# Last norm of a decoder layer: row loads issued inside the experts' block, and another operation for the offset

**Profiler page.** The page is one execution under the profiler, slowest core; times in us unless marked ns, Lnnn a source line. Parts: engine busy times, 40 slices in busy tenths (PEclk is TensorE's granted clock), DMA queues, the critical chain, the costliest instruction groups (busy, mean ns, idle before and its releaser), DMA issues. The chain is left out here.

```text
span 2467.7 us, 35055 instructions
## 1 busy us (share of the span) xinstructions
PE 2191.5 (89%) x12092; PEld 1879.6 (76%) x12093; DVE 1460.8 (59%) x1925; ACT 1208.8 (49%) x1595; POOL 830.4 (34%) x728
## 2 busy tenths in 40 slices
PE   4999999996899999996999848999999999999960
PEld 4788788885777777775788747888888888888850
DVE  6322322332788888885766465666566686675428
ACT  5322211011788888886433305555456575565423
POOL 1222122220666666663665301222222221222216
PEclk9999999998999999998999858999999999999985
DMA  4332321112533333303344247788688898896535
GB/s 162 120 113 110 111 69 43 43 42 66 163 95 75 78 78 77 78 8 92 104 158 148 98 166 247 260 289 286 214 285 290 300 387 284 312 362 206 149 94 244
DMA packets 170983, 401.34 MB, mean 163 GB/s; under 512 B 9744, under 2 KB 42512, under 8 KB 166800
## 3 DMA queue, kind: packets, MB, share of 16 engines
q1 hardware_dynamic: 151136, 332.45, 38.9%
q0 software_dynamic: 17712, 64.50, 10.4%
q10 hardware_dynamic: 2048, 3.29, 0.4%
HBM read 315.26 MB, written 84.93 MB: 162 GB/s over the span
## 5 line engine op out<-in xcount | busy, mean ns | idle before, releaser
L511 PE MATMUL p_proj_ps<-p_h_tr,p_w_hi 128*128 128x512 f32 x1536 | 478.6, 393 | 1.6 <-DVE p_qk_out L403 1.6
L1571 DVE TENSOR_TENSOR e_w_lo<-w_raw,e_w_hi 128x1024 fp32r<-128x1024 f32 x384 | 446.5, 1219 | 42.4 <-ACT e_w_hi L1535 41.3
L709 POOL TENSOR_TENSOR a_share<-a_share,a_left 128x512 f32<-128x512 f32 (+2 forms) x320 | 331.8, 1041 | 206.7 <-DVE a_left L774 198.4
L1535 ACT CAST e_w_hi<-w_raw 128x2048 fp32r<-128x2048 f32 x192 | 355.8, 1906 | 33.9 <-DMA w_raw<-w_down_in 33.8
L511 PEld LDWEIGHTS p_proj_ps<-p_h_tr,p_w_hi 128*128 128x128 f32 x1536 | 285.4, 188 | 59.2 <-issue 2.3
L511 PE MATMUL p_proj_ps<-p_h_tr,p_w_lo 128*128 128x512 f32 x768 | 299.2, 390 | 0.0
L1629 PE MATMUL e_half_ps<-e_w_hi,e_tok_tr 128*128 128x256 f32 x1536 | 280.6, 281 | 0.0
L1629 PE MATMUL e_gate_ps<-e_w_hi,e_tok_tr 128*128 128x512 f32 x768 | 250.5, 397 | 7.0 <-DVE e_tok_tr L1576 7.0
L774 DVE TENSOR_TENSOR_SCAN a_left<-a_keep,a_left,a_zero_ps 128x513 f32<-128x513 f32 x192 | 239.9, 1269 | 26.5 <-ACT a_keep L755 26.5
L1629 PE MATMUL e_out_ps<-e_w_hi,e_hid_tr 128*128 128x512 f32 x768 | 252.9, 400 | 0.0
L1629 PEld LDWEIGHTS e_half_ps<-e_w_hi,e_tok_tr 128*128 128x128 f32 x1536 | 239.1, 188 | 2.2
(11 more groups left out here) (229 smaller groups left out, 4198.3 us busy)
## 6 DMA issues: line engine op xcount, KB each, us to landing
w_raw<-w_gate_in SPq DMA_DIRECT2D x32, 2048.0 KB, 10.4
w_raw<-w_up_in SPq DMA_DIRECT2D x32, 2048.0 KB, 13.6
w_raw<-w_down_in SPq DMA_DIRECT2D x32, 2048.0 KB, 13.3
qk_scratch<-p_qk_out SPq DMA_DIRECT2D x32, 512.0 KB, 2.9
p_w_raw<-w_in_in POOLq DMA_DIRECT2D x25, 512.0 KB, 4.3
p_region<-x_in SPq DMA_DIRECT2D x16, 512.0 KB, 4.3
v_scratch<-p_region SPq DMA_DIRECT2D x32, 256.0 KB, 2.9
a_keys<-qk_scratch SPq DMA_DIRECT2D x16, 512.0 KB, 10.5
```

What stands on the lines that cost most here:

```text
L511: last = pe.matmul(proj_ps[tg][:], w[parity][:, k, :], h[:, k, tg * BANK:(tg + 1) * BANK], start=n == 0, stop=n == len(terms) - 1)
L709: pool.tensor_tensor(share_now, share_now, left[n % E_BUFS][:, i, after], ALU.mult).then_inc(weighted, 1)
L1535: act.copy(part(hi[w], h), part(raw[w][buffer], h)).then_inc(hi_ready[w], 1)
L1571: dve.tensor_tensor(quarter(lo[w], q), quarter(raw[w][0 if w == down else parity], q), quarter(hi[w], q).bitcast(F32), ALU.subtract).then_ ...
```

**Timings so far.**

| what | value |
|---|---|
| median of 3 | 2472.1 us (2470.55 to 2472.15) |
| the profiled execution's own time | 2469.88 us |
| its span | 2467.7 us |
| VectorE busy in the whole span | 1460.8 us (59%) |
| GpSimd busy in the whole span | 830.4 us (34%) |
| combine starts (first issue of a row load) | 2397.03 us |

**Reference program.**

```python
def layer_norm(x, g, b):
    mu = jnp.mean(xf, axis=-1, keepdims=True)
    var = jnp.mean(jnp.square(xf - mu), axis=-1, keepdims=True)
    y = (xf - mu) * lax.rsqrt(var + LN_EPS) * g + b
...
    h = layer_norm(DEEPNORM_ALPHA * h + mix, ln_mix_g[l], ln_mix_b[l])
    ffn = moe(h.reshape(bsz * s, d), router_w, router_b, w_gate[l], w_up[l], w_down[l])
    h = layer_norm(DEEPNORM_ALPHA * h + ffn, ln_ffn_g[l], ln_ffn_b[l])
```

**Change tried.** The row loads of the last norm, and the loads of its gain and shift, are issued by SyncE inside the experts' block, into the buffers of the raw weights. The rows wait until GpSimd has seen the last addition land. `combine` moves into the scope of these buffers, so that the scope's clearing and barrier come after it. The offset, minus mean times reciprocal of the deviation, is made by `tensor_scalar` with a pointer scalar in place of `scalar_tensor_tensor`.

```diff
--- before.py
+++ after.py
@@ -581,6 +581,13 @@
                 walk(pe, attn, conv_piece)
 
 
+def sum_rows(raw, t):
+
+
+    n, place = t // 4, t % 4
+    return raw[n // 2][n % 2][:, 2 * place:2 * place + 2, :].rearrange("p k n -> p (k n)")
+
+
 def attend(nc, const, w_raw, w_landed, w_out, qk_dram, v_dram, mixed_dram, h1_dram, sum_dram):
 
 
@@ -1383,7 +1390,7 @@
 
 
 def experts(nc, const, raw, raw_landed, first_block, more_blocks, slots, shares, tokens, block_slots, gathered,
-            w_gate, w_up, w_down, h1_dram, sum_dram):
+            w_gate, w_up, w_down, h1_dram, sum_dram, ln_g, ln_b, rows_landed, params_landed):
 
 
 
@@ -1421,6 +1428,7 @@
         gate_made, up_made = m.sem("e_gate_made"), m.sem("e_up_made")
         gated_ready, hidden_ready = m.sem("e_gated_ready"), m.sem("e_hidden_ready")
         hid_turned, hid_hi_ready, hid_ready = m.sem("e_hid_turned"), m.sem("e_hid_hi_ready"), m.sem("e_hid_ready")
+        sums_ready = m.sem("e_sums_ready")
         down_made, result_ready, result_sent = m.sem("e_down_made"), m.sem("e_result_ready"), m.sem("e_result_sent")
         passed = [m.sem(f"e_passed{i}") for i in range(3)]
         gate, up, down = range(3)
@@ -1486,6 +1494,14 @@
                         next_of(2 * pair + parity, parity, True)
                 sp.wait_ge(lo_ready[down], 4 * (EXPERTS - 2) + 4)
                 load(down, EXPERTS - 1, 0)
+
+                for w in (gate, up, down):
+                    sp.wait_ge(lo_ready[w], 4 * EXPERTS)
+                load_row(sp, raw[down][0][:, 0, :], ln_g, params_landed)
+                load_row(sp, raw[down][0][:, 1, :], ln_b, params_landed)
+                sp.wait_ge(sums_ready, 1)
+                for t in range(TILES):
+                    sp.dma_start(sum_rows(raw, t), sum_dram[t * P:(t + 1) * P, :]).then_inc(rows_landed[t], 16)
 
             @block.gpsimd
             def _(pool):
@@ -1520,6 +1536,7 @@
                     add_result(block)
 
                 blocks = in_order(pool, slot)
+                pool.sem_inc(sums_ready, 1)
                 pool.wait_ge(gathered, 16 * blocks + 32)
                 pool.sem_inc(passed[0], 1)
 
@@ -1661,23 +1678,21 @@
                 in_order(pe, slot)
 
 
-def combine(nc, ln_g, ln_b, sum_dram, out):
+def combine(nc, raw, landed, params_landed, out):
 
     ring = 4
     with ExitStack() as ctx:
         m = Memory(nc, ctx)
-        gain, shift = m.sb("c_gain", [P, D]), m.sb("c_shift", [P, D])
+        gain, shift = raw[2][0][:, 0, :], raw[2][0][:, 1, :]
         eps = m.sb("c_eps", [P, 1])
-        rows = m.sb("c_rows", [P, TILES, D])
+        rows = [sum_rows(raw, t) for t in range(TILES)]
         norm_ps = [m.ps(f"c_norm_ps{i}", [P, D]) for i in range(ring)]
         stats = [m.sb(f"c_stats{i}", [P, 2, 6]) for i in range(ring)]
         moments = [m.sb(f"c_moments{i}", [P, 2]) for i in range(ring)]
         rstd = [m.sb(f"c_rstd{i}", [P, 1]) for i in range(ring)]
         offset = [m.sb(f"c_offset{i}", [P, 1]) for i in range(ring)]
 
-        params_landed = m.sem("c_params_landed")
         const_ready = m.sem("c_const_ready")
-        landed = [m.sem(f"c_landed{i}") for i in range(TILES)]
         out_sent = m.sem("c_out_sent")
         half_stats, moments_ready = m.sem("c_half_stats"), m.sem("c_moments_ready")
         std_ready, rstd_ready, offset_ready = m.sem("c_std_ready"), m.sem("c_rstd_ready"), m.sem("c_offset_ready")
@@ -1687,10 +1702,8 @@
             @block.sync
             def _(sp):
                 for t in range(TILES):
-                    sp.dma_start(rows[:, t, :], sum_dram[t * P:(t + 1) * P, :]).then_inc(landed[t], 16)
-                for t in range(TILES):
                     sp.wait_ge(shifted, t + 1)
-                    sp.dma_start(out[t * P:(t + 1) * P, :], rows[:, t, :]).then_inc(out_sent, 16)
+                    sp.dma_start(out[t * P:(t + 1) * P, :], rows[t]).then_inc(out_sent, 16)
                 sp.wait_ge(out_sent, 16 * TILES)
 
             @block.gpsimd
@@ -1699,12 +1712,10 @@
                 pool.wait_ge(params_landed, 32)
                 for t in range(TILES):
                     pool.wait_ge(gained, t + 1)
-                    pool.tensor_tensor(rows[:, t, :], rows[:, t, :], shift[:], ALU.add).then_inc(shifted, 1)
+                    pool.tensor_tensor(rows[t], rows[t], shift, ALU.add).then_inc(shifted, 1)
 
             @block.scalar
             def _(act):
-                load_row(act, gain[:], ln_g, params_landed)
-                load_row(act, shift[:], ln_b, params_landed)
                 act.preload_act_table_set("sqrt_and_others")
                 act.wait_ge(const_ready, 1)
 
@@ -1717,7 +1728,7 @@
                     act.wait_ge(offset_ready, t + 1)
                     if t >= ring:
                         act.wait_ge(gained, t - ring + 1)
-                    act.activation(norm_ps[t % ring][:], rows[:, t, :], ACT.Identity, scale=rstd[t % ring][:],
+                    act.activation(norm_ps[t % ring][:], rows[t], ACT.Identity, scale=rstd[t % ring][:],
                                    bias=offset[t % ring][:]).then_inc(scaled, 1)
 
                 for slot in range(TILES + 1):
@@ -1734,7 +1745,7 @@
                     if t >= ring:
                         dve.wait_ge(scaled, t - ring + 1)
                     for n in range(2):
-                        dve.bn_stats(stats[t % ring][:, n, :], rows[:, t, n * BANK:(n + 1) * BANK]
+                        dve.bn_stats(stats[t % ring][:, n, :], rows[t][:, n * BANK:(n + 1) * BANK]
                                      ).then_inc(half_stats, 1)
                     dve.wait_ge(half_stats, 2 * t + 2)
                     dve.bn_aggr(moments[t % ring][:], stats[t % ring][:]).then_inc(moments_ready, 1)
@@ -1743,12 +1754,12 @@
                     dve.wait_ge(std_ready, t + 1)
                     dve.reciprocal(rstd[t % ring][:], rstd[t % ring][:]).then_inc(rstd_ready, 1)
                     dve.wait_ge(rstd_ready, t + 1)
-                    dve.scalar_tensor_tensor(offset[t % ring][:], moments[t % ring][:, 0:1], -1.0, rstd[t % ring][:],
-                                             ALU.mult, ALU.mult).then_inc(offset_ready, 1)
+                    dve.tensor_scalar(offset[t % ring][:], moments[t % ring][:, 0:1], rstd[t % ring][:], -1.0,
+                                      ALU.mult, ALU.mult).then_inc(offset_ready, 1)
 
                 def apply_gain(t):
                     dve.wait_ge(scaled, t + 1)
-                    dve.tensor_tensor(rows[:, t, :], norm_ps[t % ring][:], gain[:], ALU.mult).then_inc(gained, 1)
+                    dve.tensor_tensor(rows[t], norm_ps[t % ring][:], gain, ALU.mult).then_inc(gained, 1)
 
                 for slot in range(TILES + 2):
                     if slot < TILES:
@@ -1797,11 +1808,13 @@
             shares = e.sb("shares", [P, SLOT_BLOCKS])
             tokens, block_slots = e.sb("tokens", [P, D]), e.sb("block_slots", [P, 1], I32)
             gathered = e.sem("gathered")
+            rows_landed, params_landed = [e.sem(f"rows_landed{t}") for t in range(TILES)], e.sem("ffn_params_landed")
             route(nc, logits, first_block, more_blocks, slots, shares, tokens, block_slots, gathered, raw, raw_landed,
                   router_b, (w_gate, w_up, w_down), h1_dram)
             experts(nc, const, raw, raw_landed, first_block, more_blocks, slots, shares, tokens, block_slots, gathered,
-                    w_gate, w_up, w_down, h1_dram, sum_dram)
-        combine(nc, ln_ffn_g, ln_ffn_b, sum_dram, out)
+                    w_gate, w_up, w_down, h1_dram, sum_dram, ln_ffn_g, ln_ffn_b,
+                    rows_landed, params_landed)
+            combine(nc, raw, rows_landed, params_landed, out)
 
 
 def kernel(x, ln0_g, ln0_b, w_in, conv_w, g_conv, g_attn, w_out, ln_mix_g, ln_mix_b, router_w, router_b,
```

**Estimate beforehand.** The prediction took VectorE to set the pace of the last norm, tile after tile, within the last 70 us. It summed 2472.1 - 11.3 + 3.3 + 1.8 = 2465.9 us, range 2460 to 2475.

**Outcome.** The kernel now needs 0.58% less time.

| kernel | median | lowest to highest | ratio to before, 95% interval |
|---|---|---|---|
| before | 2471.49 us | 2470.55 to 2472.15 | |
| changed | 2457.34 us | 2453.71 to 2459.55 | 0.9942 [0.9924, 0.9959] |

The kernel is faster by 14.2 us (2471.49 - 2457.34), or 0.58%. The profiled executions took 2469.88 us before and 2457.31 us after, with spans of 2467.7 and 2455.8 us; what follows splits the 11.9 us between the spans.

A forecast was written before the change was run, and what follows sets the result against it.

The forecast's parts named there:

- the offset: VectorE's 128x1 operation in the last norm: not held by GpSimd in its new form, -11.3 us.
- the early loads and the moved barrier: Between experts and norm, and behind the norm: second tile's statistics later, +3.3 us, and one round of clearing moved, +1.8 us.
- the second half: End of the experts' block: SyncE's issuing of the row loads holds up the barrier, so the norm starts near 2406.
- The issuing: SyncE's row loads inside the experts' block: 11.64 us of issuing, from about 2391 to 2402.6.
- two rounds of clearing and barrier: Before the norm in the old kernel: two such rounds fit into the 6.5 us between 2390.5 and 2397.03.
- The round of clearing and barrier that moved behind the norm: At the kernel's end: one round of clearing semaphores and its barrier comes after the norm, +1.8 us.
- the term with the loads: From experts to norm: row loads issued inside the block start the second tile's statistics near 2407.9, not 2404.67, +3.3 us.

**Why the prediction missed the time.**

**The main cause of the gain, the offset, was named and sized rightly.** The last norm was paced by VectorE, and in 13 of the 16 tiles VectorE's offset of 128x1, which read two SBUF tensors, ended only when GpSimd's 2.34 us addition ended: 0.93 us in place of 0.16 us. As a tensor-scalar operation with a pointer scalar it takes 0.21 us beside the same addition. The prediction gave this 11.3 us: 0.78 us in each of 13 tiles and 1.2 us at the end. The kernel before with this one operation changed took 2459.37 us against 2471.38 us, 12.0 us less (7.9 to 16.1 us by the interval); between the traces of before and after it is 10.8 us, and a tile takes 2.84 us in place of 3.56 us, so 0.72 us less and not 0.78, as the new form takes 0.21 us and not 0.16. With a plain tensor_tensor of two SBUF tensors as the offset, and the loads where the change puts them, the operation took 0.94 us again and the kernel 2468.49 us: the hold goes with the second SBUF tensor and not with the one operation. The Trainium skill, in "SBUF — State Buffer", section "Who interferes with whom", says that a VectorE instruction with two SBUF inputs contends with a GpSimd instruction that reads SBUF, and that one with at most one such input does not (outside two modes that use both ports); the traces agree, with 0.93 and 0.94 us held for two SBUF tensors, and 0.21 us not held where the second operand is the one-column pointer scalar.

**The loads: the sign was wrong.** The prediction said that the early loads and the moved barrier cost 3.3 + 1.8 = 5.1 us. With the loads and the scope changed and the offset left as it was, the kernel took 2467.31 us against 2471.38 us, 4.1 us less (1.0 to 5.9 us by the interval). Both halves of the mechanism hold. The loads are early: in the kernel before the first statistics waited 5.2 us for their rows after the norm's start, and after the change they start with it. And the issuing of sixteen loads holds up the end of the experts' block: the first statistics start 15.3 us after the last addition's issue with sixteen loads in the block, and 12.0 us after it with four, and the two kernels took 2457.34 and 2453.54 us side by side. But the prediction made the second half outweigh the first, and it doesn't. It had the second tile's statistics 23.3 us after the last addition's issue (2407.9 - 2384.61), and the trace has 17.6 us. Four terms were mis-sized:

- The issuing was put at 11.64 us, as in the norm before; it took 8.88 us, 2.8 us less.
- From the end of the issuing to the norm the prediction counted 3.4 us (2402.6 to 2406); it took 1.0 us (2400.69 to 2401.68), 2.4 us less. This is the step of reading that failed. The 6.5 us between the last addition's landing and the norm before were taken for two rounds of clearing and barrier. In truth 4.80 us of them were GpSimd's drain, the last instruction of its queue at the end of the block. After the change that drain, from 2392.0 to 2396.8, runs under the issuing of the loads, which ends at 2400.69 us, and costs nothing.
- The remaining 0.5 us lie in the start of the issuing (0.16 us) and between the norm's start and its second tile (0.4 us).
- The round of clearing and barrier that moved behind the norm was to cost 1.8 us, a price for which the prediction names no row; from GpSimd's last addition to the end of the span it takes 4.0 us in place of 3.6 us, 0.4 us more.

These make 5.7 + 1.4 = 7.1 us of the miss of 8.6 us. The offset's gain, 0.5 us less than forecast by the traces, goes the other way, which leaves 2.0 us. Of these 0.6 us are the time before, which the sum took as 2472.1 us and which is 2471.49 us with a fourth execution; the other 1.4 us can't be placed: the stage up to the last addition shifts by more than that between executions of the same kernel (issued at 2385.57 and 2389.50 us in two of the changed kernel).

**The range was too narrow below.** It allowed 5.9 us below the forecast, though the term with the loads rested on two durations that no row showed apart: what the end of a block costs, and what of it can run under something else.

**What to carry to other kernels.**

Where a small VectorE operation takes several times longer beside a GpSimd addition than alone, and both end together, look whether it reads two SBUF tensors; passing the one-column operand as a pointer scalar took 12.0 us off this kernel's time. Loads that are issued ahead of a block's end saved the wait for the first rows here, but their issuing is part of the block: issue only as many as fit under what ends the block anyway, and the rest behind it. Four fitted here, with 1.75 us of issuing beside GpSimd's 4.80 us drain; no number between four and sixteen was tried. Before a gap at a block's end is priced as barriers, ask each engine's queue for its drains in it.

**What was not expected of the hardware.**

- GpSimd's drain at the end of the experts' block took 4801 ns in all eight traces, before and after, though it starts once the last addition is known to have landed. What it waits for was not tried.
- A clearing of semaphores with its barrier cost little here: from the end of that drain (2395.8) to the norm with two rounds it was 1.2 us, and from SyncE's last issue (2400.69) with one round 1.0 us.
- SyncE took 11.64 us to issue sixteen loads of 512 KB from inside the norm, in two traces, and 7.95 to 9.15 us in four traces with them inside the experts' block. In the traces of before and after, the median of one issue was 476 and 434 ns, the longest 1283 and 1049 ns. Why the issue takes less there is open.
